# Level products of a gated recurrence as column tiles of 32 keys, and a narrow matrix of 32 columns a chunk

## The diff under test

The products of a level are cut into column tiles of 32 keys. Each tile is multiplied only with the queries that its level can need: 32 queries of its own group for level 0 and for sizes of 16 and less (four tiles a chunk), 64 queries for size 64 and 32 for size 32 (two tiles a chunk). The results of level 0 and sizes 16 to 1 land in 32 columns a chunk; VectorE collects them with masks of 32 columns in `diag`, a matrix of 256 columns, and copies `diag` into A once a head, in four copies of 32 partitions. The two wide levels are copied straight into A without a mask. A and `diag` are cleared once instead of A once a head. The masks' constant shrinks from 1024 to 192 columns.

```diff
+def level_blocks(n):
+    size = LEVELS[n - 1] if n else 1
+    if size == 64:
+        return [(0, 64, 64), (1, 64, 64)]
+    if size == 32:
+        return [(0, 32, 32), (2, 96, 32)]
+    return [(g4, 32 * g4, 32) for g4 in range(4)]
+
+NARROW = [0] + [n + 1 for n, size in enumerate(LEVELS) if size < 32]
...
-        mask, cdec = sb("mask", [P, 8 * P]), sb("chunk_decay", [P, TT])
+        mask, diag, cdec = sb("mask", [P, 32 * len(NARROW)]), sb("diag", [P, T // 4]), sb("chunk_decay", [P, TT])
...
                     for c in range(TT):
-                        last = nc.tensor.matmul(core.bank(2 * (n % 2), P, c * P), a[:, c * P:(c + 1) * P],
-                                                b[:, c * P:(c + 1) * P], start=True, stop=True)
+                        for g4, first, width in level_blocks(n):
+                            keys, queries = c * P + 32 * g4, c * P + first
+                            to = 2 * (n % 2) * BANK + (32 * c if n in NARROW else queries)
+                            last = nc.tensor.matmul(core.ps[32 * g4:32 * g4 + 32, to:to + width], a[:, keys:keys + 32],
+                                                    b[:, queries:queries + width], start=True, stop=True)
...
-                own.mark(nc.vector.memset(A, 0.0))
+                if i == 0:
+                    own.mark(nc.vector.memset(A, 0.0))
+                    own.mark(nc.vector.memset(diag[:, :], 0.0))
...
                     dve.wait_ge(level_ready, i * (L + 1) + n + 1)
-                    own.link(nc.vector.copy_predicated(
-                        v3(A), mask[:, n * P:(n + 1) * P].bitcast(mybir.dt.uint32)
-                        .unsqueeze(1).to_broadcast([P, TT, P]), v3(core.bank(2 * (n % 2), T))))
+                    if n in NARROW:
+                        at = NARROW.index(n) * 32
+                        own.mark(nc.vector.copy_predicated(
+                            v32(diag[:, :]), mask[:, at:at + 32].bitcast(mybir.dt.uint32)
+                            .unsqueeze(1).to_broadcast([P, TT, 32]), v32(core.bank(2 * (n % 2), T // 4))))
+                    else:
+                        size = LEVELS[n - 1]
+                        for low in range(0, P, 2 * size):
+                            keys, queries = slice(low, low + size), slice(low + size, low + 2 * size)
+                            own.mark(nc.vector.tensor_copy(v3(A)[keys, :, queries],
+                                                           v3(core.bank(2 * (n % 2), T))[keys, :, queries]))
+                    own.join()
                     dve.sem_inc(level_taken, 1)
...
                 take_level(L)
+                for low in range(0, P, 32):
+                    group = slice(low, low + 32)
+                    own.mark(nc.vector.tensor_copy(v3(A)[group, :, group], v32(diag[:, :])[group, :, :]))
                 own.mark(nc.vector.memset(state[:, 0:P], 0.0))
```

More of the change, by code:

```diff
@@ L2820, in follow @@
         v3 = lambda b: b.rearrange("p (c n) -> p c n", n=P)
+        v32 = lambda b: b.rearrange("p (c n) -> p c n", n=32)
         blocks = lambda x, size: x[:, :].rearrange("p (m s) -> p m s", s=2 * size)
@@ L4571, in shape_constants @@
     key, query = np.arange(P)[:, None], np.arange(P)[None, :]
-    levels = [np.eye(P)] + [(key // (2 * s) == query // (2 * s)) & (key // s % 2 == 0) & (query // s % 2 == 1)
-                            for s in LEVELS]
+    key, query = key % 32, query[:, :32]
+    levels = [key == query] + [(key // (2 * s) == query // (2 * s)) & (key // s % 2 == 0) & (query // s % 2 == 1)
+                               for s in LEVELS if s < 32]
     return {k: np.ascontiguousarray(v.astype(f)) for k, v in dict(
```

## The computation

```python
def hgrn2_chunkwise(q, k, v, log_f):            # CHUNK = 64
    def step(S, xs):
        qc, kc, vc, gc = xs
        bc = jnp.cumsum(gc, axis=2)
        rel = bc[:, :, :, None, :] - bc[:, :, None, :, :]
        decay = jnp.exp(jnp.where(causal[:, :, None], rel, -jnp.inf))
        A = jnp.einsum('bhtk,bhsk,bhtsk->bhts', qc, kc, decay)
        o = jnp.einsum('bhts,bhsv->bhtv', A, vc) + jnp.einsum('bhtk,bhkv->bhtv', qc * jnp.exp(bc), S)
        b_last = bc[:, :, -1:, :]
        S = S * jnp.exp(b_last[:, :, 0, :])[..., None] + jnp.einsum('bhsk,bhsv->bhkv', kc * jnp.exp(b_last - bc), vc)
        return S, o
```

## The kernel as it stood

| | |
|---|---|
| time, median of 3 runs (lowest to highest) | 3273.71 us (3272.99 to 3277.86) |
| span of the profiled execution, its own time in the profile | 3276.3 us |
| TensorE busy | 3194.9 us (98%) |
| VectorE busy | 2128.7 us (65%) |
| GpSimd busy | 1578.4 us (48%) |
| ScalarE busy | 1243.1 us (38%) |
| the recurrence's four heads in the span | about 1905 to 2145 us |

### Its profile

One profiled execution on the slowest core, in us unless ns is written; L12 is line 12 of the kernel. 1 busy time (PEld: TensorE's weight loads), 2 busy tenths in 40 slices (PEclk: granted clock), 3 DMA queues, 4 the chain that ended last, 5 costly groups with the idle time before them and its releaser, 6 DMA issues. The chain is left out here.

```text
span 3276.3 us, 43168 instructions
## 1 busy us (share of the span) xinstructions
PE 3194.9 (98%) x16024; PEld 2539.6 (78%) x16024; DVE 2128.7 (65%) x2677; ACT 1243.1 (38%) x2368; POOL 1578.4 (48%) x1676
## 2 busy tenths in 40 slices
PE   8999999999999999999999999999999999999998
PEld 6777887888888887877677688877768778788776
DVE  5444233866666668873855666759445988887888
ACT  4333123422222224323853645554345622322324
POOL 3222333566666653332044155644516267877884
PEclk9999999999999999999999999999999999999999
DMA  3010111111111111112012011134122211111114
GB/s 104 28 28 27 39 40 48 46 52 52 52 52 52 52 50 43 46 43 57 9 39 52 21 33 30 39 103 126 29 40 84 94 46 52 48 56 52 49 46 148
DMA packets 333891, 172.32 MB, mean 53 GB/s; under 512 B 78336, under 2 KB 325632, under 8 KB 333696
## 3 DMA queue, kind: packets, MB, share of 16 engines
q1 hardware_dynamic: 330352, 161.30, 17.4%
q10 hardware_dynamic: 3344, 8.39, 0.7%
HBM read 161.26 MB, written 8.39 MB: 52 GB/s over the span
## 5 line engine op out<-in xcount | busy, mean ns | idle before, releaser
L256 POOL TENSOR_TENSOR ff_lo<-ff_raw,ff_hi 128x256 fp32r<-128x256 f32 x242 | 228.5, 946 | 271.2 <-ACT ff_hi L235 261.9
L488 POOL TENSOR_TENSOR first_lo<-cf_raw,first_hi 128x256 fp32r<-128x256 f32 x242 | 240.0, 1005 | 116.0 <-ACT first_hi L481 114.9
L280 PE MATMUL psum_all<-h_hi,ff_hi 128*128 128x512 f32 x576 | 235.6, 409 | 9.6 <-DVE h_lo L731 3.7
L488 POOL TENSOR_TENSOR ff_lo<-ffp_raw,ff_hi 128x256 fp32r<-128x256 f32 x194 | 169.8, 881 | 142.9 <-ACT ff_hi L481 142.9
L280 PE MATMUL psum_all<-h_hi,ff_lo 128*128 128x512 f32 x576 | 226.5, 393 | 0.0
L280 PE MATMUL psum_all<-h_lo,ff_hi 128*128 128x512 f32 x576 | 226.1, 393 | 0.0
L247 POOL CAST ff_hi<-ff_raw 128x256 fp32r<-128x256 f32 x116 | 55.9, 482 | 320.5 <-PE psum_all L280 305.4
L481 ACT ACTIVATE first_hi<-cf_raw 128x256 fp32r<-128x256 f32 x242 | 100.1, 417 | 269.7 <-PE psum_all L527 253.2
L2680 DVE TENSOR_TENSOR x_resid<-x_resid,psum_all 128x1024 f32<-128x1024 f32 x112 | 136.8, 1221 | 93.4 <-PE psum_all L527 92.8
L256 POOL TENSOR_TENSOR out_lo<-out_raw,out_hi 128x256 fp32r<-128x256 f32 x120 | 117.4, 981 | 158.4 <-ACT out_hi L235 151.3
L527 PE MATMUL psum_all<-ff_hidden_hi,ff_hi 128*128 128x512 f32 x480 | 186.9, 389 | 3.8 <-DVEq L2687 2.7
(11 more groups left out here) (624 smaller groups left out, 9329.7 us busy)
## 6 DMA issues: line engine op xcount, KB each, us to landing
ff_raw<-w_in_dram SPq DMA_DIRECT2D x104, 256.0 KB, 2.9
cf_raw<-ffn_w_up_dram SPq DMA_DIRECT2D x82, 256.0 KB, 2.9
cf_raw<-ffn_w_down_dram SPq DMA_DIRECT2D x52, 256.0 KB, 2.7
ffp_raw<-w_up_dram SPq DMA_DIRECT2D x41, 256.0 KB, 2.7
ffp_raw<-w_down_dram SPq DMA_DIRECT2D x41, 256.0 KB, 2.7
out_raw<-w_out_dram SPq DMA_DIRECT2D x32, 256.0 KB, 2.7
out_raw<-w_in_dram SPq DMA_DIRECT2D x32, 256.0 KB, 2.9
out_raw<-ca_wo_dram SPq DMA_DIRECT2D x32, 256.0 KB, 2.7
```

The lines of the kernel that those rows point to most:

```text
L256: self.nc.gpsimd.tensor_tensor(self.lo[slot][:, :], self.raw[raw][:, at:at + 2 * P], self.hi[slot][:, :].bitcast(F32), ALU.subtract).then_ ...
L280: last = self.nc.tensor.matmul(out[:, n:n + step], wt[slot][:, w], x[:, a], start=(k == 0 and m == 0), stop=(k == self.kts - 1 and m == 2))
L488: self.nc.gpsimd.tensor_tensor(lo, self.source(u, c), hi.bitcast(F32), ALU.subtract).then_inc(self.split_done, 1)
```

## Expected

TensorE was taken to bound the gated recurrence. Its level products save 5.0 us a head, GpSimd's limit leaves 4.5 us, and level 0 adds nothing; four heads give 18 us, so 3256 us, range 3247 to 3265.

## Measured

New time over old: 0.9948, so faster.

The changed kernel takes 3258.79 us (median of 4; 3256.32 to 3261.33) against 3275.78 us for the kernel before (median of 4), a ratio of 0.9948 with a 95% interval of 0.9935 to 0.996: 17.0 us faster.

A forecast was written before the change was run, and what follows sets the result against it.

The forecast's parts named there:

- The main mechanism: Gated recurrence: TensorE, busy 59.55 of 60 us, sets the time; its shorter stream saves time, GpSimd limits it a little.
- Two terms of the sum: Per head: 5.0 us less from level 1 to the projection after level 7, and GpSimd's limit, leaving 4.5 us.
- GpSimd's limit: GpSimd's differences and weight splits run nearly without a gap for 23.05 us, so 4.5 us a head is counted.
- VectorE's copies are off the path of the kernel before: In the recurrence, VectorE's copies get smaller and stay off the path; no size was given.
- The price of a narrow product: Six narrow levels of 64 instructions: 18.4 ns each, taken from the neighborhood attention, so 1.18 us a level, today 1.75 us.
- The case that the prediction feared: Short instructions with 32 moving columns stop overlapping: about 41 ns each, 2.6 us a narrow level, kernel about 3285 us; slower 0.03.
- the estimate was 0.65 us: Each of the two wide levels, 32 instructions using half of the column groups at a time: estimated 0.65 us.
- those 5.0 us: Level 1 to the first projection after level 7, five narrow and two wide levels: 5.0 us less of 27.1 us a head.
- 0.7 us in which GpSimd waits for VectorE: Within GpSimd's 23.05 us of differences and splits, it waited about 0.7 us for VectorE; hence 4.5 us a head counted.
- the split that ends at 2000.07 us: GpSimd's last weight split of its 23.05 us run, claimed to be needed by the projection after the last level.
- Level 0 saves nothing in three of the four heads: Level 0 saves 0.6 us, but TensorE then waits that much longer for VectorE before level 1, already 0.45 us.
- 60 us of one head: Gated recurrence: TensorE busy for 59.55 of the 60 us of one head, VectorE 43.19, GpSimd 37.94.

## Looking back

### Why the prediction was right

The forecast was 3256 us, within 3247 to 3265 us; 3258.79 us was measured. The main mechanism was right: TensorE's stream gets shorter, and GpSimd takes part of that back. Two terms of the sum were mis-sized, in opposite directions, and GpSimd's limit was put at the wrong place. That the sum came within 3 us is in part luck.

**The main cause.** The kernel is faster because TensorE makes the level products in less time where it was the engine that set the time. With the column tiles alone, VectorE's side left as before, the kernel took 3261.91 us against 3276.58 us; with VectorE's side alone, products left whole, 3276.33 us, no gain. That VectorE's copies are off the path of the kernel before, as the prediction said, holds. Whether the narrow matrix adds anything to the tiles is not shown.

**The price of a narrow product was mis-sized.** The prediction took 18.4 ns an instruction from the neighborhood attention, where 64 columns move, for products in which 32 move: 1.18 us a narrow level. Measured is 0.69 us for 64 instructions, 10.8 ns each. Half the moving columns cost 0.59 of the price. The case that the prediction feared, 41 ns an instruction, did not come. For level 1 (32 instructions with 64 moving columns, on two of the four column groups of 32 keys) the estimate was 0.65 us and 1.02 us was measured, 32 ns each; for level 2, with 32 moving columns on two groups, 0.63 us, 20 ns each. With half of the groups in use an instruction cost nearly twice as much (32 against 18.4 ns, 20 against 10.8 ns). From level 1 to level 7 the products went from about 12.2 to 1.02 + 0.63 + 5 x 0.69 = 5.1 us a head: 7.1 us saved, where the prediction had 5.0 us.

**What was given back was mis-sized too.** The prediction took 0.5 us of those 5.0 us away for GpSimd's cycle and counted 4.5 us a head. In the second head the stretch from level 1 to the first projection after level 7 got shorter by 27.10 - 23.28 = 3.82 us. Of the 7.1 us, 2.3 us went into a wait of TensorE before level 7, and the rest, about 1 us, for the most part into the projections between the levels, which take a little longer between tiles (1974.05 - 1971.10 = 2.95 us against 1981.64 - 1978.81 = 2.83 us for the twelve matmuls between two levels).

The prediction had also hoped to win 0.7 us in which GpSimd waits for VectorE. That wait is gone after the change, but the way from the difference behind level 1 to that of level 7 got only 0.4 us shorter, from 1992.82 - 1977.02 = 15.80 us to 1981.93 - 1966.54 = 15.39 us: GpSimd's pieces themselves took longer. Before, with the wait:

```profile
1990.46 0.40 POOL L247 CAST out_hi<-out_raw 128x256 fp32r<-128x256 f32 x1
...
1992.82 1.89 POOL L2866 TENSOR_TENSOR wh_decay<-wh_bT 128x1024 f32<-128x1024 f32 x1 [0.69 <-DVEq L3277]
```

The cast took 0.40 us there and 0.86 us at its place after.

**GpSimd's limit was put at the wrong place.** The prediction said that the projection after level 7 needs the split that ends at 2000.07 us. In the kernel's code that split is for a later projection. What TensorE waits for after the change is the operand of level 7: GpSimd starts its difference at 1981.93 us, four cycles after the one behind level 1; ScalarE and VectorE are done with it at 1988.98 us, and the product starts at 1989.09 us. The split that the prediction had in mind ends at 1989.58 us, within 0.2 us of the end of level 7, so the wrong link gave nearly the right time.

**GpSimd is the new limit**, which is shown by taking work from it. GpSimd needs 3.8 us for one difference and one weight split, and TensorE needed 4.5 us a level before (1986.16 - 1981.64), but about 3.6 us after. With the difference cut to half of the tokens the changed kernel took 3246.06 us, and with the low part of the splits cut to an eighth 3249.21 us, 12.7 and 9.6 us less than the changed kernel. The second cut leaves the steps from a difference to its level as they are, and the wait before level 7 still fell from 2.33 to 0.45 us in the second head. On the kernel before, the same cut gave 2.9 us with an interval that holds zero: there GpSimd's cycle was hidden behind TensorE.

A rival that had no run of its own is that GpSimd holds TensorE back by blocking VectorE: the scaling of level 7's keys takes 2.13 us beside a difference of GpSimd, and 0.69 us without one. With the low parts cut it still took 1.72 us, 0.4 us less, while the wait fell by 1.9 us, so most of the wait came from the cycle. How much shorter the cycle itself would be without VectorE beside it was not tried.

**Level 0 saves nothing in three of the four heads**, as predicted. In the second head its product got 1.01 us shorter (from 1.70 to 0.69 us; the prediction had 0.6 us), and the wait before level 1, which ends with VectorE's signal in either kernel, grew from 0.45 to 1.39 us: from level 0 to level 1 it was 1977.00 - 1971.84 = 5.16 us and is 1966.51 - 1961.43 = 5.08 us. In the first head, where TensorE doesn't wait before level 1, it saved 4.65 - 3.64 = 1.01 us.

**One reading was loose.** The prediction spoke of 60 us of one head. That was a window of 60 us inside one; a head took 67.26 us.

**The four heads differ.** From level 0 to level 0 the first head gained 66.61 - 60.64 = 5.97 us, the second 3.80 us, the third 67.26 - 64.89 = 2.37 us, where the prediction had 4.5 us for each; from the last level 0 to the end of the kernel 5.2 us were gained. The first head gained by its level 0, and its wait before level 7 was 1.12 us in place of 2.33 us. In the third head the wait before level 7 was followed by a lower granted clock, which the windows of that trace show (clock third from the end):

```profile
2050.00:2051.00 1.00, 0.20 (x22) 0.08 (x8) 1.00 (x1) 0.56 (x1) 1.00 (x1) 1.00 0.33 86
2051.00:2052.00 1.00, 0.00 (x0) 0.00 (x0) 1.00 (x2) 0.90 (x1) 0.92 (x3) 1.00 0.66 193
2052.00:2053.00 1.00, 0.47 (x36) 0.47 (x40) 0.85 (x2) 0.65 (x3) 1.00 (x2) 0.73 0.00 0
2053.00:2054.00 1.00, 1.00 (x49) 0.94 (x38) 0.85 (x2) 0.68 (x1) 0.92 (x3) 0.50 0.00 0
2054.00:2055.00 1.00, 1.00 (x4) 0.71 (x4) 1.00 (x2) 0.00 (x0) 0.16 (x1) 0.50 0.00 0
2055.00:2056.00 1.00, 1.00 (x4) 0.81 (x3) 0.85 (x2) 0.00 (x0) 0.00 (x0) 0.56 0.34 94
```

TensorE was nearly idle from 2050.2 to 2052.5 us, and then ran at the lower of its levels (0.50, 1.2 GHz) until shortly before 2056 us. The sum of what these windows are short of full clock is 0.27 + 0.50 + 0.50 + 0.44 = 1.7 us, an estimate of what it cost. The second head had the same wait of 2.33 us and kept the full clock. With the low parts of the splits shortened, the wait in the third head was 0.41 us and the clock stayed full; one profile of each doesn't show that the shorter wait kept it. A part of the 9.6 and 12.7 us that the two cuts of GpSimd's work gained can be this clock.

### What to carry to other kernels

Where TensorE was full and its products only partly needed, column tiles of 32 paid; their price is to be taken from a row with the same number of moving columns and of column groups in use. Before counting such a gain, compare the pitch of every engine in the loop, here 4.5 us for TensorE and 3.8 us for GpSimd: here the second slowest set how much of it arrived, and taking work from that one was then worth 9.6 us that it was not worth before. Look up in the code which instruction waits for which: two events 0.2 us apart in a timeline need not be cause and effect. Of two parts of one change, the one on an engine off the path was worth nothing by itself (3276.33 against 3276.58 us).

### What the runs showed of the hardware that was not expected

VectorE's busy time hides a wait. Its scaling of the keys (two inputs and the output in SBUF, 512 elements) takes 0.69 us where GpSimd is idle, but 2.07 us when it starts during GpSimd's difference; its end then follows the end of that difference. The timelines of VectorE and of GpSimd after the change:

```profile
1965.11 0.69 DVE L3302 TENSOR_TENSOR wh_level<-wh_kT,wh_decay 128x512 f32<-128x512 f32 x1
...
1970.91 2.07 DVE L3302 TENSOR_TENSOR wh_level<-wh_kT,wh_decay 128x512 f32<-128x512 f32 x1 [0.22 <-ACT wh_decay L3142]
```

```profile
1970.42 2.00 POOL L2880 TENSOR_TENSOR wh_decay<-wh_bT 128x1024 f32<-128x1024 f32 x1
1972.38 0.86 POOL L247 CAST out_hi<-out_raw 128x256 fp32r<-128x256 f32 x1
```

The difference ends at 1972.42 us and the scaling at 1972.98 us, 0.56 us later. In the rows by shape the mean of this scaling is 916 ns in the kernel before, 1642 ns after the change, and 917 ns with the difference halved. With the smaller copies alone it is 1283 ns, with the column tiles alone 1004 ns: the smaller copies let VectorE reach it earlier, and it then stands behind GpSimd. Seven of these scalings a head, 0.73 us longer each, are 5.1 us of busy time, which is why VectorE's fell by only 1.3 us a head. GpSimd's pieces grow as well: its cast took 0.40 us at 1960.38 us, where VectorE is idle, and 0.86 us beside the scaling above. The Trainium skill, on the page "SBUF — State Buffer", section "Who interferes with whom", says that a VectorE instruction with two SBUF inputs and a GpSimd instruction that reads SBUF contend, and that the one that comes second is blocked until the first has ended; this trace agrees, with 2.07 us in place of 0.69 us.

Tiles on different column groups run side by side: with 32 moving columns an instruction, which lasts 0.196 us, costs 10.8 ns when four groups are in use and 20 ns when two are. The Trainium skill, on the page "TensorEngine Tiling (Array Packing)", section "Tiling Modes", says that tiles can load weights and multiply in parallel and that changing the tiling mode drains TensorE; the first agrees with the 10.8 ns an instruction, and for the second the 0.12 us more between two levels is all that these traces show.
